# A decoder block on eight cores: the h norm and transposes written by the merge, the gate/up cast moved beside attention, merge weights loaded earlier

## What was changed

Setup no longer stages gate/up; 44 casting DMAs from DRAM to DRAM are issued by GpSimd in head 0 of the differential attention. The merge gate and branch weights are loaded at the start of the sparse attention, into SBUF that now is left free for them (the arena grows from 148 to 198 KB per partition). Merge and feed-forward part become one stage. In it the merge normalises each tile of h on VectorE (with the gain along the free dimension), transposes it in bf16 on TensorE among the next group's products, and ScalarE copies the result, which is stored to a new scratch hT_s; the feed-forward part loads it back by groups. The gated products use banks 0 to 5 in three pairs, the output and down products banks 6 and 7. x is loaded into the buffer in which h is made (3 buffers); stores of h and y go from SyncE's queue, on which also the loads are issued. The inverse root is taken on GpSimd. Gate/up weights are loaded 6 blocks ahead, not 4.

```diff
-        h.dma_start(out=c.g_ffn[:], in_=c.ffn_g_d.rearrange("o (k p) -> p (o k)", p=128)).then_inc(const_ld, 16)
+        h.dma_start(out=c.gffn_b[:], in_=c.ffn_g_d.partition_broadcast(128)).then_inc(const_ld, 16)
...
-        for j in range(22):
-            b = j % 2
-            h.wait_ge(wst_ld[b], 32 * (j // 2 + 1))
-            h.dma_start(out=c.wgu_s[j], in_=wst[b]).then_inc(wst_st[b], 16)
         h.wait_ge(const_ld, 128)
-        h.wait_ge(wst_st[0], 16 * 11)
-        h.wait_ge(wst_st[1], 16 * 11)
...
-        h.dma_start(out=c.maskcw[:], in_=c.maskcw_d).then_inc(cast_ld, 16)
-        for j in range(22):
-            b = j % 2
-            wait_pos(h, wst_st[b], 16 * (j // 2))
-            for i, wsrc in enumerate((c.wg_d, c.wu_d)):
-                h.dma_start(out=wst[b][:, i], in_=wsrc[:, j * 128:(j + 1) * 128].rearrange("(k p) c -> p k c", p=128)).then_inc(wst_ld[b], 16)
+        h.dma_start(out=c.maskcw, in_=c.maskcw_d).then_inc(cast_ld, 16)
         h.wait_ge(cast_ld, 32)
...
                                     in_=c.w_in_d[:, c0:c0 + 128].rearrange("(k p) c -> p k c", p=128)).then_inc(w_ld[hn % 2], 16)
+            if hd == 0:
+                for j in range(22):
+                    for i, wsrc in enumerate((c.wg_d, c.wu_d)):
+                        h.dma_start(out=c.wgu_s[j, :, i], in_=wsrc[:, j * 128:(j + 1) * 128].rearrange("(k p) c -> p k c", p=128)).then_inc(c.wgu_st, 16)
...
         load_cmk(h, 0)
+        gate_weight_loads(c, h)
         for C, phases in chunks:
...
+def gate_weight_loads(c, h):
+
+    for kq in range(4):
+        h.dma_start(out=c.Wmg[:, 2 * kq:2 * kq + 2, :],
+                    in_=c.w_in_d[kq * 256:(kq + 1) * 256, C_MG:C_MG + 2048].rearrange("(k p) c -> p k c", p=128)).then_inc(c.mw_ld, 16)
+    h.dma_start(out=c.Wa, in_=c.wa_d.rearrange("(k p) c -> p k c", p=128)).then_inc(c.mw_ld, 16)
+    h.dma_start(out=c.Wb, in_=c.wb_d.rearrange("(k p) c -> p k c", p=128)).then_inc(c.mw_ld, 16)
+
+
+def tail_stage(c):
...
+    ho = [cv.t(F32, D) for _ in range(3)]
+    mT = cv.t(BF16, 8, 512)
+    sg = [cv.t(F32, 512) for _ in range(4)]
+    hn = [cv.t(BF16, D) for _ in range(4)]
...
+    wr = [cv.t(BF16, 2, 8, 128) for _ in range(6)]
+    hres = [cv.t(F32, D) for _ in range(4)]
+    yo = [cv.t(F32, D) for _ in range(3)]
...
+            h.dma_start(out=c.Wo[:, 4 * kq:4 * kq + 4, :], in_=c.wout_d[kq * 512:(kq + 1) * 512, :].rearrange("(k p) c -> p k c", p=128)).then_inc(wo_ld, 16)
+        for kq in range(2):
+            h.dma_start(out=c.Wd[:, 11 * kq:11 * kq + 11, :], in_=c.wd_d[kq * 1408:(kq + 1) * 1408, :].rearrange("(k p) c -> p k c", p=128)).then_inc(wd_ld, 16)
+        for t in range(NT):
+            e = t % 8
+            h.wait_ge(sq_a, t + 1)
+            h.tensor_scalar(out=rs[:, e:e + 1], in0=ss[:, e:e + 1], scalar1=1.0 / D, scalar2=EPS, op0=ALU.mult, op1=ALU.add).then_inc(rs_p, 1)
+            h.wait_ge(rs_p, 2 * t + 1)
+            h.tensor_tensor(out=rs[:, e:e + 1], in0=rs[:, e:e + 1], in1=c.mhalf[:, 0:1], op=ALU.pow).then_inc(rs_p, 1)
...
     def sync(h):
+        def group_loads(G):
+            wait_pos(h, gy_pe, 32 * (G - 1))
+            h.dma_start(out=xg[G % 2], in_=c.xTn_s[G]).then_inc(g_ld[G % 2], 16)
+            h.dma_start(out=yag[G % 2], in_=c.yaT_s[G]).then_inc(g_ld[G % 2], 16)
+            h.dma_start(out=ybg[G % 2], in_=c.ybT_s[G]).then_inc(g_ld[G % 2], 16)
+
+        def x_load(t):
+
+            if t >= 3:
+                h.wait_ge(hn_v, t - 2)
+                h.wait_ge(h_st[t % 3], 16 * (t // 3))
+            h.dma_start(out=ho[t % 3], in_=c.x_d[t * 128:(t + 1) * 128, :]).then_inc(x_ld[t % 3], 16)
+
+        def wr_load(J):
+            if J < 22 * NG:
+                wait_pos(h, gu_pe, 2 * (J - 5))
+                h.dma_start(out=wr[J % 6], in_=c.wgu_s[J % 22]).then_inc(wr_ld[J % 6], 16)
+
+        def hT_load(G):
+            wait_pos(h, gu_pe, 44 * (G - 1))
+            h.wait_ge(hT_st, 16 * (G + 1))
+            h.dma_start(out=hT[G % 2], in_=c.hT_s[G]).then_inc(hT_ld[G % 2], 16)
+
+        group_loads(0)
+        for t in range(3):
+            x_load(t)
         for G in range(NG):
+            if G + 1 < NG:
+                group_loads(G + 1)
+            if G >= 1:
+                h.wait_ge(tr_a, 4 * G)
+                h.dma_start(out=c.hT_s[G - 1], in_=hT_sb).then_inc(hT_st, 16)
+            if G == NG - 1:
+                hT_load(0)
+                h.wait_ge(gy_pe, 2 * NQ)
+                h.wait_ge(c.wgu_st, 44 * 16)
+                for J in range(6):
+                    wr_load(J)
+            for t in range(4 * G, 4 * G + 4):
+                h.wait_ge(ho_v, 2 * (t + 1))
+                h.dma_start(out=c.h_s[t * 128:(t + 1) * 128, :], in_=ho[t % 3]).then_inc(h_st[t % 3], 16)
+                if t + 3 < NT:
+                    x_load(t + 3)
+        h.wait_ge(tr_a, 4 * NG)
+        h.dma_start(out=c.hT_s[NG - 1], in_=hT_sb).then_inc(hT_st, 16)
+        for i in range(3):
+            h.wait_ge(h_st[i], 16 * len(range(i, NT, 3)))
+        h.wait_ge(wo_pe, 2 * NT)
+        for G in range(NG):
+            for t in range(4 * G, 4 * G + 4):
+                wait_pos(h, yo_v, 3 * (t - 4) + 2)
+                h.dma_start(out=hres[t % 4], in_=c.h_s[t * 128:(t + 1) * 128, :]).then_inc(hr_ld[t % 4], 16)
+            if G + 1 < NG:
+                hT_load(G + 1)
             for j in range(22):
+                wr_load(22 * G + j + 6)
+            for t in range(4 * G, 4 * G + 4):
+                h.wait_ge(yo_v, 3 * (t + 1))
+                h.dma_start(out=c.y_d[t * 128:(t + 1) * 128, :], in_=yo[t % 3]).then_inc(y_st[t % 3], 16)
+        for i in range(3):
+            h.wait_ge(y_st[i], 16 * len(range(i, NT, 3)))
     def tensor(h):
+        def transposes(t):
+            h.wait_ge(hn_v, t + 1)
+            if t % 4 < 2:
+                h.wait_ge(ho_v, 2 * (t - t % 4 + 3) + t % 4 + 1)
+            else:
+                h.wait_ge(tr_a, t - 1)
+            for k in range(8):
+                ins = h.transpose(bkb(6 + t % 2)[:, k * 128:(k + 1) * 128], hn[t % 4][:, k * 128:(k + 1) * 128], c.ident_bf[:])
+            ins.then_inc(tr_pe, 1)
+
+        h.wait_ge(mw_ld, 96)
         for G in range(NG):
+            gb = G % 2
+            h.wait_ge(g_ld[gb], 48 * (G // 2 + 1))
+            for dc in range(8):
+                for i, (Wx, yg) in enumerate(((c.Wa, yag), (c.Wb, ybg))):
+                    q = 16 * G + 2 * dc + i
+                    b0 = 2 * (q % 3)
+                    wait_pos(h, mul_v, q - 2)
                     for k in range(8):
+                        ins = h.matmul(bk(b0), c.Wmg[:, k, i * 1024 + dc * 128:i * 1024 + (dc + 1) * 128], xg[gb][:, k, :],
+                                       start=k == 0, stop=k == 7, skip_group_check=True)
+                    ins.then_inc(gy_pe, 1)
+                    for k in range(4):
+                        ins = h.matmul(bk(b0 + 1), Wx[:, k, dc * 128:(dc + 1) * 128], yg[gb][:, k, :], start=k == 0, stop=k == 3,
+                                       skip_group_check=True)
+                    ins.then_inc(gy_pe, 1)
+                if G and 2 <= dc < 6:
+                    transposes(4 * (G - 1) + dc - 2)
             if G == 0:
+                h.wait_ge(wo_ld, 32)
+            wait_pos(h, tr_a, 4 * G)
             for qs in range(4):
                 t = 4 * G + qs
                 for n2 in range(2):
+                    if qs:
+                        h.wait_ge(ho_v, 2 * (t - 1) + n2 + 1)
+                    for dc in range(8):
+                        if qs == 0 and n2 == 0:
+                            h.wait_ge(mix_v, 8 * G + dc + 1)
+                        ins = h.matmul(bk(6 + n2), mT[:, dc, qs * 128:(qs + 1) * 128], c.Wo[:, dc, n2 * 512:(n2 + 1) * 512],
+                                       start=dc == 0, stop=dc == 7, skip_group_check=True)
+                    ins.then_inc(wo_pe, 1)
+        for G in range(NG):
+            h.wait_ge(hT_ld[G % 2], 16 * (G // 2 + 1))
+            for j in range(22):
+                J = 22 * G + j
+                b0 = 2 * (J % 3)
+                h.wait_ge(wr_ld[J % 6], 16 * (J // 6 + 1))
+                if J < 3:
+                    h.wait_ge(mul_v, NQ)
+                else:
+                    h.wait_ge(act_v, J - 2)
+                for i in range(2):
+                    for k in range(8):
+                        ins = h.matmul(bk(b0 + i), wr[J % 6][:, i, k, :], hT[G % 2][:, k, :], start=k == 0, stop=k == 7, skip_group_check=True)
+                    ins.then_inc(gu_pe, 1)
+                if G == 0 and 2 <= j < 6:
+                    transposes(4 * (NG - 1) + j - 2)
+            if G == 0:
+                h.wait_ge(wd_ld, 32)
+                h.wait_ge(tr_a, 4 * NG)
+            for qs in range(4):
+                t = 4 * G + qs
+                for n2 in range(2):
+                    wait_pos(h, yo_v, 3 * (t - 1) + n2 + 1)
                     for j in range(22):
+                        if qs == 0 and n2 == 0:
```

(205 more changed lines are left out.)

125 lines of the change are left out of this document (12 added, 113 removed).

## The computation

```python
u = rms_norm(x, attn_norm_g)
h = x + hybrid_mixer(u, ...)        # differential attention y_a, native sparse attention y_b,
                                    # (sig(mg0) * (y_a @ Wa) + sig(mg1) * (y_b @ Wb)) @ w_out
u = rms_norm(h, ffn_norm_g)
h = h + (silu(u @ w_gate) * (u @ w_up)) @ w_down      # 1024 -> 2816 -> 1024
y = rms_norm(h, final_norm_g)
```

## The kernel as it stood

| | us |
|---|---|
| three timed runs: median (lowest, highest) | 4853.6 (4823.39, 4994.95) |
| profiled execution: own time / span of the slowest core | 4840.18 / 4838.6 |
| setup, 0 to 172 | 172, 16 DMA engines busy throughout |
| norm of x, 172 to 345 | 173, TensorE busy 59 |
| differential attention and sparse projection, 345 to 1597 | 1252, TensorE busy 1003 |
| compression and what precedes the sparse attention, 1597 to 1766 | 169, clock 0.50 |
| sparse attention, 1766 to 3124 | 1358, TensorE busy 975, clock 0.73 |
| merge, weights loading, 3124 to 3199 | 75, TensorE busy 0.2 |
| merge, working, 3199 to 3706 | 507, TensorE busy 453, clock 0.96 |
| to the first gate/up product, 3706 to 3748 | 42, TensorE busy 11 |
| feed-forward part, 3748 to 4838 | 1090, TensorE busy 978, clock 0.93 |

### One profiled run, no edit

How to read it: one execution, slowest core, us unless ns; L and a number is a source line. 1 busy time by engine, 2 the same in 40 slices (tenths; PEclk the granted TensorE clock), 3 DMA queues, 4 the chain that set the end, 5 groups by cost and what they waited for, 6 DMA issues and landing times.

```text
span 4838.6 us, 81258 instructions; the slowest of 8 cores (4802.4 to 4838.6 us)
## 1 busy us (share of the span) xinstructions
PE 3597.6 (74%) x24161; PEld 1784.8 (37%) x24318; DVE 1581.3 (33%) x5452; ACT 1814.8 (38%) x4050; POOL 372.5 (8%) x733
## 2 busy tenths in 40 slices
PE   0138878787869665668679696749886998888888
PEld 0124535354435222223334243324333444444444
DVE  1135252424328025543432414113333222222222
ACT  0124737374743013446558385701111212222221
POOL 2000001010100101111101101000000000000000
PEclk9858888888779555678678596879998999999999
DMA  9651020202021800000000000152234433333322
GB/s 141 143 160 57 6 80 7 79 7 73 8 49 47 37 17 9 9 9 9 1 9 2 8 6 1 33 130 76 90 105 124 129 126 122 131 118 109 109 92 95
DMA packets 169723, 310.28 MB, mean 64 GB/s; under 512 B 91361, under 2 KB 106978, under 8 KB 161890
## 3 DMA queue, kind: packets, MB, share of 16 engines
q1 hardware_dynamic: 67922, 227.21, 14.2%
q0 software_dynamic: 101392, 77.87, 10.5%
HBM read 283.29 MB, written 61.87 MB: 71 GB/s over the span
## 4 chain that ended last, share of the span: by engine, by line
PE 61%; DVE 17%; issue 7%; DMA 7%; ACT 3%; another core or an unknown queue 2%; POOL 1%; DVEq 1%; POOLq 1%; SPq 1%; ACTq 0%
PE bank L1262 13%; PE bank L1273 6%; PE bank L459 5%; PE bank L966 5%; PE bank L941 5%; PE bank L1135 5%; PE bank L443 4%; PE bank L942 3%; PE bank L735 2%; PE bank L1141 2%; PE bank L420 2%; DMA arena<-x 2%; PE bank L939 2%; DVE arena L530 1%
## 5 line engine op out<-in xcount | busy, mean ns | idle before, releaser
L986 ACT ACTIVATE arena<-bank 128x512 bf16<-128x512 f32 (+3 forms) x1728 | 769.9, 567 | 575.0 <-PE bank L939 297.7
L1262 PE MATMUL bank<-arena 128*128 128x512 bf16 x2752 | 619.7, 386 | 15.9 <-DVE arena L1321 13.0
L492 ACT ACTIVATE arena<-bank 128x512 bf16<-128x512 f32 (+3 forms) x1152 | 547.3, 629 | 177.0 <-PE bank L443 175.9
L966 PE MATMUL bank<-arena 128*128 128x65 bf16 x5424 | 346.0, 204 | 206.9 <-DVE arena L1053 194.0
L459 PE MATMUL bank<-arena 128*128 128x129 bf16 x4224 | 401.8, 243 | 58.8 <-DVE arena L530 26.6
L966 PEld LDWEIGHTS bank<-arena 128*128 128x128 bf16 x5424 | 235.0, 102 | 548.5 <-issue 544.8
L1262 PEld LDWEIGHTS bank<-arena 128*128 128x128 bf16 x2816 | 278.8, 99 | 356.1 <-issue 35.4
L459 PEld LDWEIGHTS bank<-arena 128*128 128x128 bf16 x4224 | 283.9, 108 | 227.6 <-issue 224.8
L1135 PE MATMUL bank<-arena 128*128 128x512 bf16 x1003 | 243.6, 395 | 112.6 <-DMA arena<-w_out 74.9
L1273 PE MATMUL bank<-arena 128*128 128x512 bf16 x1384 | 303.9, 379 | 9.3 <-DVE arena L1329 8.1
L941 PE MATMUL bank<-arena 64*128 64x512 bf16 x1152 | 288.5, 395 | 28.3 <-DVE arena L1045 28.3
(11 more groups left out here) (180 smaller groups left out, 3944.0 us busy)
## 6 DMA issues: line engine op xcount, KB each, us to landing
arena<-wgu_s SPq DMA_DIRECT2D x176, 512.0 KB, 3.5
arena<-xTn_s SPq DMA_DIRECT2D x48, 1024.0 KB, 5.2
arena<-x SPq DMA_DIRECT2D x64, 512.0 KB, 5.7
h_s<-arena POOLq DMA_DIRECT2D x32, 512.0 KB, 6.6
arena<-h_s SPq DMA_DIRECT2D x8, 2048.0 KB, 10.1
y<-arena POOLq DMA_DIRECT2D x32, 512.0 KB, 3.0
wgu_s<-arena SPq DMA_DIRECT2D x22, 512.0 KB, 3.4
xTn_s<-arena SPq DMA_DIRECT2D x8, 1024.0 KB, 4.9
```

The costliest lines, as they stand in the source:

```text
L492: h.activation(out=pbuf[u % 6][:, lo:512], in_=bk(4 + u % 4)[:, lo:512], func=AF.Exp, scale=0.125).then_inc(ex_a, 1)
L966: ins = h.matmul(bk(o)[:, qs * 65:qs * 65 + 65], P[:, qs * 128:(qs + 1) * 128], V[:, kt, g, 0:65], start=first, stop=s["last"], skip_group ...
L986: h.activation(out=pbuf[u % 6][0:m, lo:hi], in_=bk(u % 4)[0:m, lo:hi], func=AF.Exp, scale=0.125).then_inc(ex_a, 1)
L1262: ins = h.matmul(bk(4 + 2 * (j % 2) + i), wr[J % 4][:, i, k, :], hT[:, k, :], start=k == 0, stop=k == 7, skip_group_check=True)
```

## On the chip

New time over old: 0.926, so faster.

The changed kernel takes 4489.86 us (median of 4 runs, 4464.79 to 4571.55); its ratio to the kernel before is 0.926, 95% interval 0.911 to 0.942. The profiled execution took 4464.99 us with a span of 4463.0 us, against 4840.18 and 4838.6. In some executions of every kernel the cores of one or both dies show a lower granted clock and the time is some per cent longer, so ratios, spans and lowest times here go by the others, called undisturbed (4464.79, 4464.99 and 4514.74 us for the changed kernel), unless said otherwise.

What follows compares the result with a forecast made beforehand. TensorE's stream was taken to set the pace from the merge on, with stretches of only waiting ahead of it. Removed 417 us less added 143 us saves 274 us, so 4840 becomes about 4566 us, range 4490 to 4670.

Steps and rivals of the forecast that it cites:

- Setup: Setup stage: staging gate/up through SBUF held it to 172 us, TensorE's step released near 57 us; about 115 us go.
- The cast beside head 0: Differential attention, head 0: the casts run beside its projection and first masks, adding 25 us.
- The weights loaded early: Merge weights: a 74.9 us wait goes; added are 10 us in the selected attention and 12 us loading the first merge group.
- The merge, end to end: Merge: waits of 74.9 and 36.6 us go; bf16 transposes add 31, output product 16, first group's load 12 us.
- The 16 us for a buffer's store and reload in the output product: Output product: store and reload take 12.3 us against three tiles of 3.5 us, adding 2 us a group, 16 in all.
- the forecast's way to no gain: Output product: each tile paced by 12.3 instead of 3.5 us, 282 us back, about 4848 us; within 2% given 0.06.
- The feed-forward part with the stage boundary: Feed-forward and stage boundary: 170 us of transposes and some 20 us between stages go; gate/up loads add 25 and 24 us.
- The 170 us: Feed-forward part: the fp32 transposes go with their waits, 62.1 + 107.7 = 170 us.
- The 20 us: Between the stages: of 42 us there, some 20 us are no transposes and go too.
- Gate/up loads behind the h reloads: Feed-forward part: loads queue on SyncE's queue, adding 25 us in the first group, 3 in each later one, 24 us.
- may rise a little: Feed-forward part: TensorE's clock, 0.93 there, may rise a little without the gaps; no time was put on it.
- the seven in this forecast: Added costs, all estimates, across the kernel: 31, 25, 10, 16, 25, 24 and 12 us, together 143 us.

## Afterwards

### Why the forecast of 4566 us was near, and what in it was mis-sized

The main cause is the rewritten tail (merge and feed-forward part). With the old merge and feed-forward part kept, and only the cast and the weight loads moved, the kernel took 4716.4 us; with the new tail it took 4464.8 us, so the tail is worth 252 of some 359 us between the lowest runs (4823.4 to 4464.8). The mechanism is the one that was forecast: fp32 transposes with their waits (62.1 us busy, 107.7 us idle) leave the feed-forward part, and TensorE's products run without a break, 114.0 us a group against 137.1. How the 252 us divide among the parts of the tail is read from the traces; only the price of a pause was tested alone. The direction and the kind of each removed wait were right. The sum came out 102 us short in the profiled executions: 274 us were forecast and the span fell by 376. The median of 4489.86 us touches the lower end of the range (4490 to 4670), and the two lowest runs, near 4465, lie below it. That the total came so near is in part luck, as several of the sizes below were wrong and some of them offset each other. By terms:

- Setup, forecast to shrink by 115 us because the stage held 172 us while TensorE's step was released near 57: it shrank by 131. The 57 was a misreading: the step had waited 50.6 us from the start of the program, so about 121 us were there to go. With fewer transfers about, the constants themselves arrived sooner as well; the wait for them fell from 27.6 to 20.9 us, and with the cast put back into setup it was 27.8 again.
- The cast beside head 0, forecast at 25 us, cost 55. The failed step is the reckoning that transfers which had kept all 16 DMA engines busy in setup would mostly hide behind a projection. Issued in one row, they kept them full again: from 209 to 345 us the DMA share reads 1.09, GpSimd stood still 54.7 and 28.5 us between its issues, and the masks behind them came late (TensorE waited 37.9 us for one). GpSimd's order was how the delay reached head 0, not its source: issued in the norm stage the same casts gave head 0 its 267 us back and stretched the norm stage from 165 to 231 us. Spread over three heads they left about 12 of the 55 us and the kernel took 4419.8 us. The Trainium skill, "DMA: Bandwidth & Descriptors", section "Issuing engines are not separate DMA queues", says that DMAs of all issuing engines run on the same 16 DMA engines and interleave; the trace agrees: with the casts moved into the norm stage, the loads of x on SyncE's queue kept that stage waiting 162.4 instead of 95.7 us beside GpSimd's casts.
- The weights loaded early, forecast as 75 us less waiting, against 12 us for the first merge group and 10 us in the sparse attention: 53 us net. In the traces TensorE's wait fell from 74.9 to 19.7 us and the sparse attention took 2 us more, 53 us net as well, because 19.7 stands for 12 and 2 for 10. Loaded late again in the changed kernel, the stretch to the first gate/up product was 45 us longer, the sparse attention 4 us shorter and the span 34 us longer, so the move by itself is worth 34 to 41 us there.
- The merge, end to end, was forecast 53 us shorter (75 + 37 - 31 - 16 - 12) and was 105. Its transposes in bf16 took 0.45 us for each tile's eight in the chain, 13 us in the merge (19.5 us of busy time with those of the last group), not 31. The 16 us for a buffer's store and reload in the output product did not appear: its products wait 2.4 us in all, the landings being 5.3 + 4.6 = 9.9 us against 10.4 us for three tiles (the forecast's 3.45 us a tile was read from rows of gate products; sixteen output products show 3.61). That also settles the forecast's way to no gain, each tile paced by the 12.3 us of its store and reload: with three buffers nothing was paced. Waits that the sum had left out went too: 15.7 us of output products for the mix became 2.4. And the 2048 products took about 10 us less (456 us of busy time before, 458 with the 13 us of transposes in it after), at a granted clock of 0.99 instead of 0.96.
- The feed-forward part with the stage boundary was forecast 141 us shorter (170 + 20 - 25 - 24) and was 190. The 170 us went as forecast. The 20 us, taken from the 42 us between the stages as no transposes, were counted twice: 29.5 us of waiting for transposes and 7.8 us of transposes fill that stretch and stand in the 170 already. About as much was left out: the products' own waits of 15.9 us (gate/up, mostly behind the last transposed tile) and 9.3 us (down) went too. Gate/up loads behind the h reloads cost 16.1 us once, not 25, and nothing in later groups, not 24 (3 us in each of seven would be 21); with the loads six blocks ahead no such wait shows there. And the pause itself has a price beyond its length. A pause of 13.0 us put back ahead of each group, with no other work, made the group's 352 gate/up products take 78.94 instead of 75.97 us. In the kernel before, the first 49 products of the eight groups took 11.92 to 13.52 us and later ones 10.74, some 15 us in all, which the forecast mentioned ("may rise a little") but did not count. The Trainium skill, "TensorE: Matmul & The Clock Gate", section "HAM oscillation — how this bites in real kernels", says that a wait between bursts lets the clock fall to its lower level and the next burst begins there; the trace agrees, with a granted clock of 0.69 in the pause, 0.79 in the 14 us behind it and 1.00 from there on.

What stays open: the sparse projection and compression moved by a few us between runs with no part of the change in them; 14 of the 131 us of setup did not come back with the cast; and what GpSimd waited for between its issues is not shown.

### What to carry to other kernels

Where a stage begins each group with transposes between two engines, move them into the stage before, among products that have banks of their own: the gain is the waits, the work and the slow products behind each gap, here 23 us of 137 a group, against 14 us for all the transposes in their new place. Moving a large transfer out of a stage in which all wait gains only what its new place doesn't give back, so compare the DMA share of both places and spread it: 44 casts in a row cost 55 us, two at a time about 12. When a sum of many small costs is added as a margin, check each against the slack of its buffers first; two of the seven in this forecast, the reloads behind the output product and the loads of the later feed-forward groups, were zero. And see that no stretch is counted both as a stage boundary and among the waits of a line: 20 us were here.

### What was not expected of the hardware

GpSimd issued a cast in 0.87 us but did not run on: after 15 issues it stood 54.7 us and after 30 another 28.5 us, with the DMA share at 1.09, and an elementwise mask behind them had to wait. A bf16 transpose of 128x128 among products cost little on TensorE: eight took 0.45 us in the chain, 56 ns each (19.5 us of busy time for 256), where 256 fp32 ones at the start of the groups had taken 62.1, in part at the lower clock (0.58 granted in one such stretch). A pause of 13 us cost about 3 us more on resuming.
